# Block products for every gate and query, and the short state-space products ahead of them

## The chip, the cores and the metric

The kernel runs on one core of one Trainium2 chip. The metric is the device time of one execution in microseconds, the median of several runs.

## The reference

One step of a one-layer decoder on 576 rows: 512 of a prompt and 8 sequences of 8 sample tokens. All arithmetic is f32. What matters here is the combined input projection of the normed rows `h` and the state-space branch:

```python
z = h @ w_in
u, q, kvc, kvs, kvw, g_nsa, g_a, g_b = jnp.split(z, cuts, axis=-1)
y_ssm, ssm_state = s5_scan(u, h0, lam_re, lam_im, log_dt, b_re, b_im, c_re, c_im, d_skip)
zg = jax.nn.gelu(y_ssm)
glu = zg * jax.nn.sigmoid(zg @ w_glu + b_glu)
...
merged = jax.nn.sigmoid(g_a) * a_br + jax.nn.sigmoid(g_b) * b_br
# s5_scan: 32 groups of 16 channels, 64 complex states each
h = associative_scan((a_bar, b_bar @ u)) + a_cum * h0
y = (h.real @ c_re - h.imag @ c_im) + d_skip * u        # the last term is the skip product
```

Attention (`nsa_attention`), the output projection, sixteen experts and a gated embedding follow; the change leaves them alone.

## The kernel before

Features lie on the partitions. `hT` holds the normed rows turned, 8 tiles of 128 features by 576 rows; a product of 128 output features takes 8 matmuls for each half of the rows (288 columns). PSUM has eight banks; jobs take six of them in turn, in the order that `make_plan` writes down. `begin(key)` on TensorE waits until the job six places earlier has been emptied; `take` and `empty` on VectorE or ScalarE read a bank and free it. Each engine runs its own program in order, and semaphores tie them.

The stretch that the change touches runs on TensorE in this order: key and value products (`kv`), gate 0 in the straight form (`gate_products`, 32 matmuls for `g_a` and `g_b`), the turned inputs (`x`), half of gate 1, the transposes `vt`, the taps `k` of the state-space convolution, the other half of gate 1, the drive products `d`, eight query products, then gates 2 to 6 as block products, the state-space outputs `y`, gate 7, and the products of the gated unit.

A block product (`gate_sum_products`) makes the four quarters (two weight halves by two row halves) from seven half-size products of 4 matmuls each, 28 in all, with sums of inputs ahead and sums of outputs behind. VectorE makes the row sums `s_gate` once and two weight sums in `t1_gate` and `t2_gate` for each product (`weight_sums`), and adds partial results (`add_gate_parts`); ScalarE copies partial results from PSUM before TensorE adds the next part to the same bank, takes the tanh, and writes the gates to DRAM in two writes of 288 KB (`gates_by_features`, semaphores `tg_out`). The stage buffers are `stage_a` in the `vt` area and `stage_b` in `gluT`.

Between these, VectorE walks the states: `spread`, its work space, is the second half of `gluT`; seven steps inside the blocks, seven over the blocks, and four `carried_into` calls; then the final states, which signal `walked`, for which the `y` products wait. GpSimd multiplies `uc` by the skip weights (line 1067).

SP issues nearly all loads and stores in one queue, in program order: the gate weights `g1`, the sixteen loads of the query weights (line 776), the new key and value outputs (825 to 831), a 2 MB copy of the window cache from DRAM to DRAM (833), a small write `gate_rows` and, after its landing, sixteen reads back (838 to 845), the taps' writes (850, semaphores `k_out`), the eight reads that lay them out as `w_toep` (855), then `g2`, `glu`, `g3`. The taps come from `ks`, which shares `raw` with the weight sums.

## Time and profile before

| | us |
|---|---|
| median of 3 runs (783.44 to 785.08) | 784.72 |
| the profiled execution | 783.84 |
| its span, first to last instruction | 782.0 |
| TensorE busy in the span | 753.1 |
| VectorE, ScalarE, GpSimd busy | 380.0, 201.7, 101.2 |
| mean granted TensorE clock | 0.997 |

The profile is one execution with every instruction's start and duration. The chain of work that ended last is followed back from the last instruction: it names at each step what the next had waited for. A timeline line gives start, duration (of several merged instructions, from the first start to the last end), engine, source line, operation, output and inputs, shape and count; in brackets the idle time before it and what ended it. Records of f32 matmuls come two for a matmul of the code, those of transposes one for one. Times of the chain leave out the overlap of pipelined matmuls, so its starts lie 0.1 to 0.2 us behind those of the timeline.

### The profile page before, as it was taken

The numbers are of one execution on the slowest core, as the hardware profiler recorded it, in microseconds if no ns is written. First come the engines' busy times: TensorE is split into PE (matmuls) and PEld (weight loads), VectorE is DVE, ScalarE is ACT, GpSimd is POOL, SyncE is SP. The second block draws the span as 40 slices with busy tenths as digits, with TensorE's granted clock in tenths as the row PEclk, the third lists the DMA queues.
The fourth block names the chain that finished last, engine by engine and source line by source line (L and its number), as shares of the span: only waits on it lengthen the run. The fifth ranks groups of instructions, "written<-read, shape, count | busy, mean of one in ns | idle before, by whom it ended". The sixth has DMA issues, their size and how long they took to land.

```text
span 782.0 us, 13225 instructions
## 1 busy us (share of the span) xinstructions
PE 753.1 (96%) x5200; PEld 483.8 (62%) x5200; DVE 380.0 (49%) x853; ACT 201.7 (26%) x478; POOL 101.2 (13%) x154
## 2 busy tenths in 40 slices
PE   8999999999999999988999999999999999998995
PEld 5455588777778787655566774445656565553442
DVE  3279522997323224656645578435631211214866
ACT  3010212112223355455434100144111111123223
POOL 3000006000000011234520100011210110015002
PEclk9999999999999999999999999999999999999998
DMA  9640393750573359400011487013899999996002
GB/s 323 169 129 0 99 296 142 78 159 31 169 117 53 111 183 270 126 1 1 1 70 55 126 294 289 0 41 130 330 407 410 415 419 415 417 368 198 19 15 107
DMA packets 81160, 136.49 MB, mean 175 GB/s; under 512 B 33798, under 2 KB 57418, under 8 KB 76882
## 3 DMA queue, kind: packets, MB, share of 16 engines
q1 hardware_dynamic: 64572, 110.14, 42.5%
q0 software_dynamic: 3728, 13.38, 5.0%
q10 hardware_dynamic: 12798, 12.12, 4.6%
q8 instruction: 42, 0.69, 0.4%
q14 instruction: 20, 0.16, 0.1%
HBM read 116.52 MB, written 21.19 MB: 176 GB/s over the span
## 4 chain that ended last, share of the span: by engine, by line
PE 81%; DMA 9%; DVE 4%; ACT 3%; issue 1%; POOL 0%; SPq 0%; DVEq 0%; POOLq 0%; ACTq 0%
PE ps L1221 24%; PE ps L1313 10%; PE ps L1687 6%; PE ps L1935 6%; PE ps L1482 4%; PE ps L1819 4%; PE ps L1228 3%; PE ps L1807 3%; DMA merged<-in_w_exp_down 3%; DMA w_slot<-in_w_exp_down 3%; PE ps L1851 2%; PE ps L1568 2%; PE ps L1516 2%; PE ps L1549 2%; DMA wgu<-expert_rows,pos_i 1%
## 5 line engine op out<-in xcount | busy, mean ns | idle before, releaser
L1221 PE MATMUL ps<-w_slot,hT 128*128 128x396 f32 (+1 forms) x176 | 64.0, 523 | 0.3 <-DVE hT L2011 0.3
L1221 PE MATMUL ps<-hT,w_slot 128*128 128x288 f32 x256 | 63.1, 407 | 0.0
L1221 PEld LDWEIGHTS ps<-hT,w_slot 128*128 128x128 f32 x256 | 48.3, 190 | 13.9 <-issue 0.8
L3025 DVE SCALAR_TENSOR_TENSOR th<-th,ps 128x256 f32<-128x256 f32 x12 | 5.1, 421 | 102.9 <-ACT th L2281 102.9
L1221 PEld LDWEIGHTS ps<-w_slot,hT 128*128 128x128 f32 x176 | 33.1, 190 | 28.6 <-issue 10.0
L1819 PE MATMUL ps<-w_slot,hT 128*32 128x256 f32 x544 | 49.7, 380 | 0.0
L1313 PE MATMUL ps<-hT,w_slot 128*128 128x288 f32 x144 | 37.3, 407 | 0.0
L1482 PE MATMUL ps<-qg,w_slot 128*128 128x288 f32 x128 | 35.9, 414 | 0.0
L2762 DVE TENSOR_REDUCE nm_p<-ps 128x2 f32<-128x256 f32 (+3 forms) x32 | 24.9, 818 | 16.9 <-PE ps L1516 16.8
L1819 PEld LDWEIGHTS ps<-w_slot,hT 128*32 128x32 f32 x544 | 26.3, 110 | 10.0 <-issue 2.3
L1090 POOL TENSOR_TENSOR hT<-hT,w_p 128x512 f32<-128x512 f32 (+3 forms) x11 | 25.1, 2283 | 53.9 <-DVE w_p L2393 53.9
L1313 PEld LDWEIGHTS ps<-hT,w_slot 128*128 128x128 f32 x144 | 27.3, 190 | 7.6 <-issue 0.2
L1221 PE MATMUL ps<-onsaT,w_slot 128*128 128x288 f32 x128 | 31.2, 406 | 0.0
L1807 PE MATMUL ps<-wgu,hT 128*128 128x256 f32 x128 | 28.9, 382 | 0.9 <-DVE hT L2393 0.9
L2183 ACT ACTIVATE hT<-ps,nm_p 128x128 f32<-128x128 f32 (+3 forms) x44 | 22.5, 524 | 23.3 <-DVE nm_p L2762 23.3
L2034 ACT ACTIVATE hT<-ps 128x512 f32<-128x512 f32 (+1 forms) x14 | 7.2, 554 | 82.7 <-PE ps L1730 71.0
L1221 PEld LDWEIGHTS ps<-onsaT,w_slot 128*128 128x128 f32 x128 | 24.3, 190 | 6.7
L1819 PE MATMUL ps<-wgu,hT 128*32 128x256 f32 x352 | 28.4, 379 | 0.0
L1807 PEld LDWEIGHTS ps<-wgu,hT 128*128 128x128 f32 x128 | 23.9, 190 | 6.7 <-issue 2.5
L2393 DVE TENSOR_TENSOR qg<-qg,ps 128x288 f32<-128x288 f32 x18 | 8.2, 455 | 39.6 <-PE ps L1313 39.5
L1482 PEld LDWEIGHTS ps<-qg,w_slot 128*128 128x128 f32 x128 | 22.6, 190 | 7.3 <-issue 2.8
L1851 PE MATMUL ps<-merged,actT 128*32 128x512 f32 x160 | 25.4, 595 | 0.5 <-ACT actT L2285 0.5
(515 smaller groups left out, 1395.6 us busy)
## 6 DMA issues: line engine op xcount, KB each, us to landing
w_slot<-in_w_in SPq DMA_DIRECT2D x10, 1024.0 KB, 8.6
merged<-in_w_exp_down SPq DMA_DIRECT2D x10, 1024.0 KB, 16.0
wgu<-in_w_exp_gate SPq DMA_DIRECT2D x8, 1024.0 KB, 13.5
wgu<-in_w_exp_up SPq DMA_DIRECT2D x8, 1024.0 KB, 15.6
w_slot<-in_w_exp_gate SPq DMA_DIRECT2D x8, 1024.0 KB, 12.9
w_slot<-in_w_exp_up SPq DMA_DIRECT2D x8, 1024.0 KB, 15.1
w_slot<-in_w_exp_down SPq DMA_DIRECT2D x6, 1024.0 KB, 14.3
expert_rows<-onsaT ACTq DMA_DIRECT2D x12, 512.0 KB, 8.5
```

Source lines behind the costliest of these rows:

```text
L1090: pool.tensor_tensor(p4, p4, w_p[:, i].rearrange("p a b -> p (a b)").unsqueeze(2).broadcast_to([P, 4, n]), ALU.mult).then_inc(pr_scaled, 1)
L1221: ins = pe.matmul(out, a, b, start=(n == 0), stop=(n == len(pairs) - 1))
L1228: ins = pe.matmul(out[64 * c:64 * c + 64, 0:n], a, b[c], start=(k == 0), stop=(k == len(pairs) - 1))
L1313: ins = pe.matmul(o[:, 0:HALF], weights[:, k], rows[:, k], start=(first and k == 0), stop=(k == 3), skip_group_check=True)
L1482: ins = pe.matmul(o[:, 0:HALF], wk("so", D, 0, 4)[:, j, P * m:P * m + P], gluT[:, j, HALF * h:HALF * h + HALF], start=(j == 0), stop=(j == 3))
L1687: ins = pe.matmul(o, rows[:, k], weights[:, k], start=(k == 0 and i in (1, 2, 5)), stop=(k == 3), skip_group_check=True)
L1807: ins = pe.matmul(ps[:, 2 + u, FF * w:FF * w + FF], hgT[:, u, k], w0[:, w, k], start=(k == 0), stop=(k == KD - 1))
L1819: ins = pe.matmul(ps[g:g + 32, 2 + u, FF * w:FF * w + FF], hgT[:, u, k, g:g + 32], gate_up_slot(l)[:, w, k], start=(k == 0), stop=(k == KD ...
L1851: ins = pe.matmul(ps[g:g + 32, 4 + c, :], actT[:, u, f, g:g + 32], down_slot(l)[:, f, 512 * c:512 * c + 512], start=(f == 0), stop=(f == 1))
L1935: ins = pe.matmul(o, rows[:, k], weights[:, k], start=(k == 0 and i in (1, 2, 5)), stop=(k == 3), skip_group_check=True)
L2183: ins = act.activation(probs[i % PBUFS][:, (2 * c + kh) * n:(2 * c + kh) * n + n], ps[:, 2 * (at % 2) + kh, 0:n], ACT.Exp, bias=nm_p[:, at ...
L2762: dve.tensor_reduce(nm_p[:, at], ps[:, 2 * (at % 2):2 * (at % 2) + 2, 0:n], axis=X, op=ALU.max, negate=True).then_inc(pr_max, 1)
```

## The change

`SUMS` lists ten block products: gate 0, two query pairs, then gates 1 to 7; the straight forms go. A query pair is two heads' columns as the two weight halves; ScalarE evicts its quarters with the scale, straight into `qT`. Behind the key and value products TensorE now makes `vt` at once, the first four matmuls of gate 0 in a seventh bank (`bank`, `begin`), then `x`, `k` and `d`, then the other 24 matmuls of gate 0 (with its second part made early), then the rest in order of `SUMS`. ScalarE empties all `vt` banks. The taps `ks` move from `raw` to the columns of query heads 2 and 3, and ScalarE waits for `k_out` before it evicts the second query pair. `spread` moves to the first half of `gluT`, and VectorE waits for the landing of gate 0's two writes before it uses it. VectorE's walk is cut into pieces between `add_parts` and `weight_sums`, and VectorE makes the skip product behind `walked`. SP's program keeps its order; weight slots are freed by the new products. The diff, cut to its core (the bodies of what is removed stand in the listing above; `weight_sums` keeps its body):

```diff
+SUMS = [("g", 0), ("q", 0), ("q", 1)] + [("g", m) for m in range(1, KD)]
+LAST_SUM = len(SUMS) - 1
...
+    for i in range(8):
+        p.add(("vt", i), "act")
...
-            ks = raw[:].rearrange("p (u g n) -> p u g n", u=2, g=4)
+            ks = flat(qT)[:, 2 * ROWS:2 * ROWS + 1024].rearrange("p (u g n) -> p u g n", u=2, g=4)
...
+            if key == ("gA", 0):
+                return ps[:, RING, :]
...
-        def gate_quarters(m):
...
+        def quarters(n):
...
+            kind, m = SUMS[n]
+            if kind == "q":
+                w = wk("q", 512)
+                return [w[:, 4 * (i % 2):4 * (i % 2) + 4, P * (2 * m + i // 2):P * (2 * m + i // 2) + P] for i in range(4)]
...
+        def corners(n):
+            kind, m = SUMS[n]
+            if kind == "q":
+                return (qT[:, 2 * m, 0:HALF], qT[:, 2 * m + 1, 0:HALF], qT[:, 2 * m, HALF:ROWS], qT[:, 2 * m + 1, HALF:ROWS])
+            early, late = stage_b[:, 2 * m % 4], stage_b[:, (2 * m + 1) % 4]
+            return early[:, 0], early[:, 1], late[:, 0], late[:, 1]
...
 
-            pool.wait_ge(pe_done, PLAN.done(("x", 4)))
-            pool.wait_ge(par_ld, PARS)
-            pool.tensor_tensor(uc, uc, d_b[:].unsqueeze(1).broadcast_to([NCH, CH, SSM_W]), ALU.mult).then_inc(ud_made, 1)
...
-            pool.wait_ge(*emptied(("q", 3, 1)))
+            pool.wait_ge(*emptied(("gA", SUMS.index(("q", 1)))))
+            pool.wait_ge(gate_added, SUMS.index(("q", 1)) + 1)
...
-            def gate_sum_products(m):
...
+            def part(o, weights, rows, first):
+                for k in range(4):
+                    ins = pe.matmul(o[:, 0:HALF], weights[:, k], rows[:, k], start=(first and k == 0), stop=(k == 3), skip_group_check=True)
+                return ins
+            def first_part(n):
+                pe.wait_ge(*sums_loaded(n))
+                part(begin(("gA", n)), quarters(n)[0], hT[:, 0:4, 0:HALF], True).then_inc(gate_parts, 1)
+            def sum_products(n):
...
+                b11, b21, b12, b22 = quarters(n)
+                if n:
+                    first_part(n)
+                else:
+                    finish(part(begin(("gB", n)), b21, hT[:, 4:8, lo], True))
+                a = bank(("gA", n))
+                c = begin(("gC", n))
...
                 part(a, t2_gate, s_gate[:, 1], False).then_inc(gate_parts, 1)
-                finish(part(begin(("gB", m)), b21, hT[:, 4:8, lo], True))
-                pe.wait_ge(gate_copied, 3 * j + 3)
+                if n:
+                    finish(part(begin(("gB", n)), b21, hT[:, 4:8, lo], True))
+                pe.wait_ge(gate_copied, 3 * n + 3)
...
-                pe.wait_ge(gate_added, j + 1)
-                pe.wait_ge(t_made, 4 * j + 4)
...
-            for m in range(KD_A):
-                gate_products(m)
+            pe.wait_ge(v_made, 1)
+            for i in range(8):
+                o = begin(("vt", i))
+                for j in range(4):
+                    q = 4 * i + j
+                    ins = pe.transpose(o[:, P * j:P * j + P], vn[:, q // 2, q % 2], ident[:])
+                finish(ins)
+            first_part(0)
             pe.wait_ge(ucg_made, 1)
             for i in range(5):
                 o = begin(("x", i))
                 for j, g in enumerate(range(7 * i, min(7 * i + 7, NG))):
                     ins = pe.transpose(o[:, NCH * j:NCH * j + NCH], ucg[:, g], ident[0:NCH, 0:NCH])
-                finish(ins)
...
-            gate_products(KD_A, (0,))
-            for i in range(8):
-                o = begin(("vt", i))
-                for j in range(4):
-                    q = 4 * i + j
-                    ins = pe.transpose(o[:, P * j:P * j + P], vn[:, q // 2, q % 2], ident[:])
                 finish(ins)
...
-            gate_products(KD_A, (1,))
...
-            pe.wait_ge(*w_need["q"])
-            for m in range(GQA):
-                for h in range(2):
-                    query_products(m, h)
-            for m in range(KD_S, KD - 1):
-                gate_sum_products(m)
+            for n in range(LAST_SUM):
+                sum_products(n)
...
-            gate_sum_products(KD - 1)
+            sum_products(LAST_SUM)
...
+            for i in range(8):
+                o = take(("vt", i))
+                copy(None, vt[:, 4 * i:4 * i + 4].rearrange("p a b -> p (a b)"), o)
+            for i in (1, 3):
...
-            def take_gates(m, stage, halves=(0, 1)):
...
-            def take_gate_sums(m):
...
-            for m in range(KD_A):
-                take_gates(m, stage_a)
...
-            take_gates(KD_A, stage_b, (0,))
...
-            take_gates(KD_A, stage_b, (1,))
...
-            for m in range(GQA):
-                for h in range(2):
-                    take_query(m, h)
-            for m in range(KD_S, KD - 1):
-                take_gate_sums(m)
+            def take_sums(n):
...
+                if kind == "q":
+                    if m:
+                        for u in range(2):
+                            act.wait_ge(k_out[u], 16 * 4)
+                    for i, (dst, key) in enumerate(((c11, "gA"), (c22, "gC"), (c12, "gA"))):
+                        act.wait_ge(gate_parts, 4 * n + (i + 1))
+                        act.activation(dst, bank((key, n))[:, 0:HALF], ACT.Copy, scale=SCALE).then_inc(gate_copied, 1)
+                    o = take(("gA", n))
+                    empty(act.activation(c21, o[:, 0:HALF], ACT.Copy, scale=SCALE))
+                    return
+                for b in (2 * m, 2 * m + 1):
+                    if gates_out(b % 4, b):
+                        act.wait_ge(tg_out[b % 4], 16 * gates_out(b % 4, b))
+                if m == 2:
+                    act.wait_ge(blocks_walked, 1)
...
+                act.wait_ge(gate_shaped, 3 * m + 3)
+                act.dma_start(tg_dram[m][:, :, 0:HALF], stage_b[:, 2 * m % 4]).then_inc(tg_out[2 * m % 4], 16)
+                o = take(("gA", n))
+                empty(act.activation(c21, o[:, 0:HALF], ACT.Tanh, scale=0.5))
+                act.wait_ge(*emptied(("gA", n)))
+                act.dma_start(tg_dram[m][:, :, HALF:ROWS], stage_b[:, (2 * m + 1) % 4]).then_inc(tg_out[(2 * m + 1) % 4], 16)
+            for n in range(LAST_SUM):
+                take_sums(n)
 
...
+            def weight_sums(n):
+                b11, b21, b12, b22 = quarters(n)
...
+            def add_parts(n):
+                def add(part, o):
+                    if SUMS[n][0] == "q":
+                        return dve.scalar_tensor_tensor(part, o[:, 0:HALF], SCALE, part, ALU.mult, ALU.add)
+                    return tt(part, part, o[:, 0:HALF], ALU.add)
+                c11, c12, c21, c22 = corners(n)
+                b21 = quarters(n)[1]
+                dve.wait_ge(gate_copied, 3 * n + 1)
+                empty(add(c11, take(("gB", n))))
+                tt(b21, b21, t2_gate, ALU.subtract).then_inc(t_made, 1)
+                dve.wait_ge(gate_copied, 3 * n + 2)
+                dve.wait_ge(gate_parts, 4 * n + 4)
+                add(c22, bank(("gA", n))).then_inc(gate_added, 1)
+                dve.wait_ge(gate_copied, 3 * n + 3)
+                empty(add(c12, take(("gC", n))))
+            weight_sums(0)
...
+            o = take(("k", 1))
+            empty(dve.tensor_copy(ks[:, 1].rearrange("p g n -> p (g n)"), o))
+            dve.wait_ge(gates_made, NT)
+            dve.tensor_scalar(tgate[:, 0:4], tgate[:, 0:4], 1.0, None, ALU.add).then_inc(gates_made, 1)
+            dve.tensor_scalar(tgate[0:64, 4], tgate[0:64, 4], 1.0, None, ALU.add).then_inc(gates_made, 1)
+            dve.wait_ge(*emptied(("h0",)))
+            for i in range(1, 6, 2):
+                take_drive(take, empty, i, lambda d, s: dve.tensor_copy(d, s))
+            a11, a12, a21, a22 = hT[:, 0:4, 0:HALF], hT[:, 4:8, 0:HALF], hT[:, 0:4, HALF:ROWS], hT[:, 4:8, HALF:ROWS]
+            tt(s_gate[:, 0], a21, a22, ALU.add).then_inc(sums_made, 1)
...
+            add_parts(0)
+            weight_sums(1)
...
-            for b in range(2 * KD_A):
-                dve.wait_ge(tg_out[b], 16 * gates_out(b, 2 * KD_A))
...
-            for b in (2, 3):
-                dve.wait_ge(tg_out[b], 16 * gates_out(b, 2 * KD_S))
-            spread = flat(gluT)[:, 4 * HALF:8 * HALF]
+            for b in range(2):
+                dve.wait_ge(tg_out[b], 16)
+            spread = flat(gluT)[:, 0:4 * HALF]
...
-            for j in range(1, CH):
+            def walk_in_blocks(j):
...
-            for u in range(2):
-                dve.wait_ge(k_out[u], 16 * 4)
-            weight_sums(KD_S)
-            link(dve.tensor_scalar(walk[:, 0, 0], pq[:, CH - 1, 0], 1.0, None, ALU.mult))
+            for j in (1, 2):
+                walk_in_blocks(j)
+            add_parts(1)
+            weight_sums(2)
+            for j in (3, 4, 5):
+                walk_in_blocks(j)
+            add_parts(2)
+            weight_sums(3)
+            for j in (6, 7):
+                walk_in_blocks(j)
+            dve.tensor_scalar(walk[:, 0, 0], pq[:, CH - 1, 0], 1.0, None, ALU.mult).then_inc(blocks_walked, 1)
             link(dve.tensor_scalar(walk[:, 0, 1], pq[:, CH - 1, 0], 1.0, None, ALU.mult))
...
-            for m in range(2):
-                for q in range(2):
-                    carried_into(2 * m + q)
-                add_gate_parts(KD_S + m)
-                weight_sums(KD_S + m + 1)
+            for b in (1, 2, 3):
+                walk_over_blocks(b)
+            add_parts(3)
+            weight_sums(4)
+            for b in (4, 5, 6, 7):
+                walk_over_blocks(b)
+            add_parts(4)
+            weight_sums(5)
+            for q in (0, 1):
+                carried_into(q)
+            add_parts(5)
+            weight_sums(6)
+            for q in (2, 3):
+                carried_into(q)
+            add_parts(6)
+            weight_sums(7)
...
-            for m in range(KD_S + 2, KD - 1):
-                add_gate_parts(m)
-                weight_sums(m + 1)
-            dve.wait_ge(ud_made, 1)
+            link(tt(uc, uc, d_b[:].unsqueeze(1).broadcast_to([NCH, CH, SSM_W]), ALU.mult))
+            for n in range(7, LAST_SUM):
+                add_parts(n)
+                weight_sums(n + 1)
...
```

## Rows read from the trace of the kernel before

**Rows 1.** The page, busy us and share of the span of each engine.

```profile
PE 753.1 (96%) x5200; PEld 483.8 (62%) x5200; DVE 380.0 (49%) x853; ACT 201.7 (26%) x478; POOL 101.2 (13%) x154
```

**Rows 2.** Chain of work that ended last: start us, us, work, records.

```profile
93.88 15.72 PE ps L1221 x64
109.60 2.01 PE ps L1340 x32
...
119.42 3.49 PE ps L1351 x32
122.91 1.96 PE ps L1360 x128
...
132.83 4.15 PE ps L1373 x128
...
168.22 67.90 PE ps L1313 x280
236.12 1.75 PE ps L1389 x16
```

**Rows 3.** Timeline of SP's DMA issues: start us, us, line, out<-in.

```profile
94.97 14.63 SPq L776 DMA_DIRECT2D w_slot<-in_w_in  x16
...
119.05 0.82 SPq L833 DMA_DIRECT2D out<-in_cache_win_kv  x1
...
145.05 7.23 SPq L855 DMA_DIRECT2D vn<-kernel_taps  x8
```

**Rows 4.** Timeline of ScalarE, a gate write's issue, first eviction of gate 2.

```profile
119.90 0.54 ACTq L2086 DMA_DIRECT2D gates_by_features<-qg  x1
...
170.28 0.41 ACT L2097 ACTIVATE qg<-ps 128x288 f32<-128x288 f32 x1 [1.61 <-PE ps L1313]
```

**Rows 5.** DMA issues, 40:300, then 119:133 us: KB, us to landing.

```profile
w_slot<-in_w_in SPq DMA_DIRECT2D x16, 128.0 KB, 3.7
...
gates_by_features<-qg ACTq DMA_DIRECT2D x1, 288.0 KB, 13.1
...
gate_rows<-tgate SPq DMA_DIRECT2D x1, 6.0 KB, 12.7
```

**Rows 6.** Line 2105's six gate writes from 180.9 us on, to landing.

```profile
DMA to landing us min/median/max: 2.5/2.6/4.1
```

**Rows 7.** Timeline of VectorE, 84 to 200 us.

```profile
84.68 2.56 DVE L2522 SCALAR_TENSOR_TENSOR gm<-gm,uc 128x2304 f32<-128x2304 f32 x1
...
137.45 1.35 DVE L2393 TENSOR_TENSOR bbar_vt<-hT 128x1152 f32<-128x1152 f32 x1
...
142.77 0.17 DVE L2611 TENSOR_SCALAR walk<-pw 128x16 f32<-128x16 f32 x1
...
143.59 1.28 DVE L2393 TENSOR_TENSOR qg<-walk,hst 128x128 f32<-128x128 f32 x4
...
160.70 0.69 DVE L2393 TENSOR_TENSOR raw<-w_slot 128x512 f32<-128x512 f32 x1
...
163.59 0.41 DVE L2393 TENSOR_TENSOR walk<-walk,hst 128x32 f32<-128x32 f32 x3
...
170.03 0.90 DVE L2393 TENSOR_TENSOR cst<-pwr,hst 128x196 f32<-128x196 f32 x2
...
176.93 0.46 DVE L2393 TENSOR_TENSOR qg<-qg,ps 128x288 f32<-128x288 f32 x1
...
195.96 0.42 DVE L2665 TENSOR_TENSOR cst<-hst,pw 128x144 f32<-128x144 f32 x1
```

**Rows 8.** Timeline of TensorE, first and last work of the span.

```profile
1.95 4.10 PE L1239 MATMUL ps<-ident 128*128 128x128 f32 x18 [1.95 <-POOL ident_b L1038]
...
769.70 3.60 PE L1935 MATMUL ps<-merged,hT 128*128 128x512 f32 x8
```

**Rows 9.** Windows: stretch, us, busy by engine, granted clock (1.00 full), DMA.

```profile
778.00:782.00 4.00, 0.00 (x0) 0.00 (x0) 1.41 (x2) 0.00 (x0) 0.09 (x1) 0.50 0.68 262
```

**Rows 10.** Timeline of GpSimd, the skip product.

```profile
126.47 8.87 POOL L1067 TENSOR_TENSOR uc<-uc,d_b 72x4096 f32<-72x4096 f32 x1
```

More of the change, by code:

```diff
@@ L235, with gate_sums, last_of @@
 COMPRESSED = {("pre", 0): 1, ("kc", 0): 2, ("vcp", 0): 3, ("vcs", 0): 4}
-KD_A = 1
-def gate_jobs(p, m, halves=(0, 1)):
-    for h in halves:
-        for w in ("ga", "gb"):
-            p.add((w, m, h), "act")
-KD_S = KD_A + 1
-def gate_sums(p, m):
-    p.add(("gB", m), "dve")
-    p.add(("gC", m), "dve")
-    p.add(("gA", m), "act")
+SUMS = [("g", 0), ("q", 0), ("q", 1)] + [("g", m) for m in range(1, KD)]
+LAST_SUM = len(SUMS) - 1
+def gate_sums(p, n):
+    p.add(("gB", n), "dve")
+    p.add(("gC", n), "dve")
+    p.add(("gA", n), "act")
+def last_of(*pairs):
+    return ("gA", max(SUMS.index(pair) for pair in pairs))
 def gates_out(buf, n):
@@ L1210, in begin @@
             def begin(key):
-                if PLAN.at[key] >= RING:
+                if PLAN.at[key] >= RING and key != ("gA", 0):
                     pe.wait_ge(*freed(key))
@@ L1303, in gate_sum_products @@
-            def gate_sum_products(m):
-                j = m - KD_S
-                lo, hi = slice(0, HALF), slice(HALF, ROWS)
-                b11, b21, b12, b22 = gate_quarters(m)
-                pe.wait_ge(*w_need[f"g{m // 2}"])
-                def part(o, weights, rows, first):
-                    for k in range(4):
-                        ins = pe.matmul(o[:, 0:HALF], weights[:, k], rows[:, k], start=(first and k == 0), stop=(k == 3), skip_group_check=True)
-                    return ins
-                a = begin(("gA", m))
-                part(a, b11, hT[:, 0:4, lo], True).then_inc(gate_parts, 1)
-                c = begin(("gC", m))
+            def part(o, weights, rows, first):
+                for k in range(4):
+                    ins = pe.matmul(o[:, 0:HALF], weights[:, k], rows[:, k], start=(first and k == 0), stop=(k == 3), skip_group_check=True)
+                return ins
@@ L2121, in _ @@
-            for i in range(0, 8, 2):
-                o = take(("vt", i))
-                copy(None, vt[:, 4 * i:4 * i + 4].rearrange("p a b -> p (a b)"), o)
             o = take(("k", 0))
             copy(None, ks[:, 0].rearrange("p g n -> p (g n)"), o)
-            take_gates(KD_A, stage_b, (1,))
             act.wait_ge(*emptied(("h0",)))
@@ L2136, in _ @@
+            for n in range(LAST_SUM):
+                take_sums(n)
             for i in range(8):
@@ L2577, in add_gate_parts @@
-            def add_gate_parts(m):
-                j = m - KD_S
-                early, late = stage_b[:, 2 * m % 4], stage_b[:, (2 * m + 1) % 4]
-                b21 = gate_quarters(m)[1]
-                dve.wait_ge(gate_copied, 3 * j + 1)
-                o = take(("gB", m))
-                empty(tt(early[:, 0], early[:, 0], o[:, 0:HALF], ALU.add))
-                tt(b21, b21, t2_gate, ALU.subtract).then_inc(t_made, 1)
-                dve.wait_ge(gate_copied, 3 * j + 2)
-                dve.wait_ge(gate_parts, 4 * j + 4)
-                tt(late[:, 1], late[:, 1], bank(("gA", m))[:, 0:HALF], ALU.add).then_inc(gate_added, 1)
-                dve.wait_ge(gate_copied, 3 * j + 3)
-                o = take(("gC", m))
-                empty(tt(early[:, 1], early[:, 1], o[:, 0:HALF], ALU.add))
```

152 lines of the change are left out of this document (48 added, 104 removed).

## The prediction

> **What bounds the kernel now.** I read the page's busy shares first: TensorE is busy for 96% of the span, no other engine for half of it [rows 1]. Then the chain of work that ended last: from 93.88 us to the skip-and-state products at 236.12 us it is TensorE alone, one product behind the other with no wait between them [rows 2]. So a matmul taken out of this stretch is worth its full pitch, as long as nothing else comes late. Last I read the queues that feed the stretch, because they have idle covers today that the change removes: SP's queue, the transfers, VectorE [rows 3 to 7].
>
> **What is taken out.** A 128x288 matmul of the code leaves two records; the five block products between 168.22 and 236.12 are 280 records in 67.90 us, 0.2425 us a record, 0.485 us a matmul, 13.58 us for a product of 28 matmuls [rows 2]. The straight form needs 32 for the same outputs. Gates 0 and 1 and two pairs of queries change form: 4 x 4 = 16 matmuls, 16 x 0.485 = 7.76 us off TensorE's path. That is all that leaves it; transposes, taps and drive products only move.
>
> **TensorE's new order, step by step.** Key and value products end at 93.88. The `vt` transposes follow (3.49 us), then the first four matmuls of pair 0 (1.94), the `x` transposes (2.01), taps (1.96), drive (4.15) [rows 2]: the drive ends at 107.43. ScalarE empties all eight `vt` banks; its evictions stay ahead of TensorE, so I cost this at nothing (cover: the six-bank ring; without it 0.6 us a bank). `weight_sums(0)`, three operations of 0.69 us [rows 7], runs on VectorE while that waits for `uc`: nothing. Pair 0 has 24 matmuls left (11.64 us), and it made B early, so between its third and fourth block nothing covers ScalarE's copy of the sum: copy start 0.12 us behind the matmuls, 0.41 us long [rows 2, 4], so a bubble of 0.6 us (bounds 0.5 and 0.8). Pair 1, the first query pair, starts at 107.43 + 11.64 + 0.6 = 119.67. The row sums (four of 1.35 us, begun some 0.5 us after the drive) each land just before their block. Query weights are issued from 94.97 to 109.6 and land 3.7 us later [rows 3, 5], before 118, when VectorE first wants them. With no other wait pair 2 would start at 119.67 + 13.58 = 133.25 and `y` at 133.25 + 7 x 13.58 = 228.3, 7.8 us early: the straight matmuls run a trifle slower than the others (15.72 / 32 = 0.491 us [rows 2]), and that pays for the bubble.
>
> **The wait that replaces it.** The state walk uses `spread` as its work space, and that moves to `stage_b` 0 and 1, where pair 0's gates are staged. So VectorE, before the walk, waits until both of pair 0's gate writes have landed. The first is issued at about 118.9, the second when pair 0 is done and its tanh taken, 119.67 + 0.6 = 120.25. Behind this wait on VectorE stand the walk's set-up (0.82 us: 142.77 to 143.59), two of seven block steps (17.11 / 7 = 2.444 each, 4.89), and then `add_parts(1)` (0.46 + 0.69 + 0.46 = 1.6) [rows 7]; TensorE's last block of pair 1, at 119.67 + 11.64 = 131.31, waits for its result.
>
> When do the writes land? A gate write that has the transfer engines to itself lands after 2.6 us [rows 6]. But at 119.05 SP issues the 2 MB copy of the window cache, and a gate write issued at 119.90 landed 13.1 us later, at 133.0; SP's own tiny `gate_rows` write behind the copy took 12.7 us [rows 3 to 5]. Pair 0's writes are issued into the same place. Today nobody waits for that landing. Terms: two writes then stand behind the copy instead of one (0 to 1.4 us more, the second being issued 1.35 us after the first; I take 0.8), and SP reaches the copy earlier, as one 288 KB gate write no longer disturbs the loads of the query weights (0 to 2.6 us, what such a write takes alone [rows 6]; I take 1.0). Landing: 133.0 + 0.8 - 1.0 = 132.8, bounds 130.4 and 134.4. The result for TensorE is there at 132.8 + 0.82 + 4.89 + 1.6 = 140.1: TensorE idles for 8.8 us. Its last block takes 1.94; pair 2 starts at 142.05, and `y` at 142.05 + 95.06 = 237.1, 1.0 us later than the 236.12 of before (bounds -1.4 and +2.6).
>
> **A second wait of the same size stands behind it.** The taps move to the place of query columns 2 and 3, so ScalarE's first eviction of pair 2 waits until all taps are written. SP issues those writes only after the `gate_rows` round trip and is past their landing at 145.05 [rows 3]; 144.1 with my 1.0 us. TensorE's third block of pair 2 needs that eviction, 0.5 us later: 144.6, against 142.05 + 3.88 = 145.9. So it costs nothing more, but with the first wait gone it would hold pair 2 as if it had started at 140.7: alone nearly the same price. The two waits have one root, the window copy ahead of them.
>
> **The clock.** TensorE's last matmuls before the end of the span run 3.60 us from 769.70; from 778 us on the granted clock is 0.50, that is 1.2 GHz [rows 8, 9]. So an idle stretch of 4.5 to 5 us brought the lower level; 8.8 us is longer. At the start 18 transposes took 4.10 us, 0.228 each, where the `vt` transposes of the same size take 3.49 / 32 = 0.109 [rows 2, 8]: the first 4.1 us of work went at half pace, a loss of 2.05 us. I add 2.1 (bounds 0 and 2.1). The page "TensorE: Matmul & The Clock Gate" of the Trainium skill, section "Part 1: The HAM clock gate", has idleness lower the clock anywhere in a kernel; no row here shows it in the middle of one.
>
> **What I cost at nothing, and where it would show.** Each later product of 13.58 us leaves VectorE some 9.3 us between `weight_sums` and the next `add_parts`. Three block steps are 7.3; two block steps, four small copies and three steps over blocks (6.44 / 7 = 0.92 each) are 8.5; two `carried_into` are 6.9 (170.03 to 176.93) [rows 7]. All fit, the second by 0.8 us. The skip product on VectorE, 72x4096, is not in the trace: from the 128x2304 operation of 2.56 us it is 4.5, and GpSimd's own 8.87 [rows 7, 10] is the upper bound; behind the final-state work (eight operations, the first of 0.42 us [rows 7], so at most 3.4) it fits pair 7's gap at 4.5, and would cost some 3 us at 8.87. I take 4.5, the same engine's row. Later weight loads (`g2`, `glu`, `g3`) get their slots one to three products ahead of need, 13.58 us each. Everything behind `y` keeps its order and moves with it.
>
> **Sum.** The profiled execution took 783.84 us (span 782.0). 783.84 + 1.0 + 2.1 = 786.9. Its time lies 0.9 below the median of 784.72, so against the median: 787.8, rounded to 787.7.
>
> **Rivals.** (a) Faster: both transfers are there in time and all 7.8 us stay, 776.9. It decides at TensorE's last block of pair 1: the gate writes landed by 131.31 - 7.3 = 124.0 and the taps by 136.6; the landings of before say 133.0 and 145.05 [rows 3, 5]. For it speaks the 2.6 us of an undisturbed write; against it, that SP's order is untouched. Chance 0.12. (b) The stall without the price of the clock, or with little of it: 784.72 + 1.0 = 785.7. For it: granted clock 1.00 through all the small gaps of before. Chance 0.17. (c) The write gets its turns between the pieces of the copy, lands in about half of the 13.1 us, at 126.8, and pair 2 waits for the taps instead, as from 140.7: 784.7 - 0.3, and up to 2.1 for the clock, 784.4 to 786.5. The page "DMA: Bandwidth & Descriptors" of the Trainium skill, section "Queues, rings and completion order", says that an engine goes round its queues packet by packet, with several descriptors to a packet; by that the write should need few turns. The 13.1 us speak against it. Chance 0.10. (d) As forecast, and VectorE's pieces also overrun a gap, above all pair 3's with 0.8 us to spare or pair 7's with the skip product: 2.5 us more, 790.2 (a step over blocks too many is 0.9, the skip product at its upper bound 3). Chance 0.08. The forecast keeps 0.53.
>
> **How the numbers follow.** Predicted: 787.7. With the bounds of landing and clock the forecast's own range is 783.3 to 789.4. Leaving out (a) and the upper end of (d) puts the range at 783.8 to 790.2. A measurement of this kernel tells 0.2%, 1.6 us, from no change: below 783.15 is (a), 0.12; within 1.6 us are (b) and half of (c), and little of the forecast's lower end, 0.24; above are the rest, 0.64.
>
> **What would show it.** Right: in the changed kernel's TensorE waits one gap of 6 to 9 us ahead of a block product near 131, put down to VectorE; VectorE idle from about 123 to 132, released by a transfer of the gates; a stretch of granted clock at 0.5 near 136 to 144; `y` at about 239. If `y` stands near 229 and no gap is there, (a); a gap put down to ScalarE near 137 to 145 is (c). A gap elsewhere in 93 to 120 would mean that I missed a wait in the new short products. If SP's window copy is issued over 5 us earlier than 119, the argument falls.

## The result and the profile after

The changed kernel takes 790.67 us (median of 7 runs, 788.45 to 791.89), beside 784.72 us for the kernel before on the same chip (median of 7, one of them at 981.56): a ratio of 1.008, interval 1.006 to 1.010. The profiled execution took 791.47 us. The sign is that of the forecast; the size, +5.95 us, is about twice the +3.0 that was forecast, and 0.5 us above the upper end of the range.

The page, busy us and share of each engine, answers to [rows 1]. TensorE does 1.8 us less work and the span is 7.6 us longer, so time was added in which it does nothing or goes slowly.

```profile
PE 751.3 (95%) x5168; PEld 480.9 (61%) x5168; DVE 397.0 (50%) x878; ACT 205.9 (26%) x488; POOL 94.0 (12%) x153
```

The chain of work that ended last (start us, us, what) is no longer TensorE alone as in [rows 2]. It goes through a transfer of the gates and through VectorE's walk before it comes back to TensorE.

```profile
121.41 12.45 DMA gates_by_features<-qg
...
133.99 0.18 DVE walk L2595
...
140.71 0.38 DVE qg L2531
...
141.13 99.64 PE ps L1304 x400
240.77 1.75 PE ps L1386 x16
```

`y` (the last line) stands at 240.77, 4.65 us later than before. The waits of TensorE from 85 to 300 us (engine, line, what it waited for: us, times, longest) have one large entry; those of VectorE from 119 to 145 us say what was behind it.

```profile
PE ps L1304 <- DVE qg L2531: 8.6, 1, 8.6
...
PE ps L1374 <- issue: 0.4, 1, 0.4
```

```profile
DVE walk L2595 <- DMA gates_by_features<-qg: 9.6, 1, 9.6
```

SP's timeline answers to [rows 3]. The window copy goes out at 119.00, where it was at 119.05 before; `gate_rows` behind it has landed at 132.69, and the taps only then go out.

```profile
94.94 16.50 SPq L786 DMA_DIRECT2D w_slot<-in_w_in  x16
...
119.00 0.82 SPq L843 DMA_DIRECT2D out<-in_cache_win_kv  x1
119.88 0.49 SPq L848 DMA_DIRECT2D gate_rows<-tgate  x1
132.69 5.45 SPq L855 DMA_DIRECT2D tgate_s<-gate_rows  x16
138.19 5.13 SPq L860 DMA_DIRECT2D kernel_taps<-qg  x8
```

ScalarE's timeline, for [rows 4]: the two gate writes that VectorE waits for, and its first eviction of query pair 2, which may not start before the taps have landed. By then they have: what ended ScalarE's wait is TensorE.

```profile
120.06 0.61 ACTq L2114 DMA_DIRECT2D gates_by_features<-qg  x1
...
121.41 0.52 ACTq L2118 DMA_DIRECT2D gates_by_features<-qg  x1
...
147.77 0.41 ACT L2095 ACTIVATE qg<-ps 128x288 f32<-128x288 f32 x1 [1.98 <-PE ps L1304]
```

TensorE's timeline around the gap, and the windows over it (stretch, length, busy us of PE, PEld, DVE, ACT, POOL, granted clock, DMA share, GB/s). The 16 records behind the gap take 6.52 us, 16 ahead of it 4.04: 2.48 us more. The granted clock is 1.00 while TensorE works, falls within the gap (0.84 over 133 to 137 us) and is 0.50, that is 1.2 GHz, to its end and into the work that follows.

```profile
128.53 4.04 PE L1304 MATMUL ps<-bbar_vt,w_slot 128*128 128x288 f32 x16
141.13 6.52 PE L1304 MATMUL ps<-hT,w_slot 128*128 128x288 f32 x16 [8.56 <-DVE qg L2531]
```

```profile
129.00:133.00 4.00, 3.57 (x15) 2.47 (x13) 0.00 (x0) 0.00 (x0) 0.00 (x0) 1.00 0.16 54
133.00:137.00 4.00, 0.00 (x0) 0.00 (x0) 2.81 (x10) 0.00 (x0) 0.00 (x0) 0.84 0.10 17
137.00:141.00 4.00, 0.00 (x0) 0.00 (x0) 3.86 (x11) 0.00 (x0) 0.00 (x0) 0.50 0.15 22
141.00:145.00 4.00, 3.87 (x8) 2.87 (x9) 3.90 (x10) 0.00 (x0) 0.00 (x0) 0.50 0.25 49
```

So much was forecast in kind. Not forecast is a second stretch at 0.50, in the attention stage, where before keeps 1.00. From `y` to the end of the span it is 548.8 us here (789.6 - 240.77) and 545.9 before (782.0 - 236.12): 2.9 us. The windows, and TensorE's timeline just ahead:

```profile
363.00:367.00 4.00, 2.40 (x12) 1.30 (x13) 1.52 (x5) 1.07 (x4) 2.06 (x1) 0.68 0.00 0
367.00:371.00 4.00, 4.00 (x18) 2.29 (x16) 2.61 (x3) 1.58 (x5) 0.69 (x1) 0.50 0.00 0
```

```profile
362.09 1.10 PE L1496 MATMUL ps<-kcbd,qg 128*128 128x64 f32 x8 [0.72 <-ACT hT L2169]
363.71 0.28 PE L1507 MATMUL ps<-causal,ident_b 128*128 128x128 bf16 x2 [0.51 <-ACT hT L2169]
365.08 0.40 PE L1507 MATMUL ps<-causal,ident_b 128*128 128x128 bf16 x2 [1.08 <-ACT pc L2161]
365.40 2.93 PE L1513 MATMUL ps<-kt,qg 64*128 64x384 f32 x8
```

Before has the same three idle spots at the same products, and its eight score products behind them take 1.56 us, not 2.93; a window and two lines of its timeline:

```profile
358.00:362.00 4.00, 2.58 (x17) 1.51 (x18) 2.50 (x7) 0.69 (x3) 2.44 (x1) 1.00 0.00 0
```

```profile
359.70 0.29 PE L1510 MATMUL ps<-causal,ident_b 128*128 128x128 bf16 x2 [1.08 <-ACT pc L2175]
359.92 1.56 PE L1516 MATMUL ps<-kt,qg 64*128 64x384 f32 x8
```

The questions for the experiments: are the landing and the taps' wait the whole of the first loss; is the clock behind the gap its own price; and does the loss behind `y` belong to the change?

### The profile page after: what moved, and what is told of

Its sections match the earlier page's. It is cut to its first block, busy times and chain, and to the rows that moved or that the text cites. A ratio compares the mean times of both kernels' runs of the same rounds, so it can differ in the third digit from the quotient of the medians.

```text
span 789.6 us, 13225 instructions
## 1 busy us (share of the span) xinstructions
PE 751.3 (95%) x5168; PEld 480.9 (61%) x5168; DVE 397.0 (50%) x878; ACT 205.9 (26%) x488; POOL 94.0 (12%) x153
## 4 chain that ended last, share of the span: by engine, by line
PE 80%; DMA 10%; DVE 5%; ACT 3%; issue 2%; DVEq 0%; POOL 0%; ACTq 0%; POOLq 0%; SPq 0%
PE ps L1304 16%; PE ps L1228 16%; PE ps L1684 6%; PE ps L1932 6%; PE ps L1479 4%; PE ps L1816 4%; PE ps L1235 3%; PE ps L1804 3%; DMA merged<-in_w_exp_down 3%; DMA w_slot<-in_w_exp_down 3%; PE ps L1848 2%; PE ps L1565 2%; PE ps L1513 2%; PE ps L1546 2%; DMA gates_by_features<-qg 2%
## 5 line engine op out<-in xcount | busy, mean ns | idle before, releaser
L1304 PE MATMUL ps<-hT,w_slot 128*128 128x288 f32 x240 | 64.5, 419 | 8.6 <-DVE qg L2531 8.6
L1304 PEld LDWEIGHTS ps<-hT,w_slot 128*128 128x128 f32 x240 | 46.8, 197 | 22.3 <-DVE qg L2531 9.0
L1304 PE MATMUL ps<-bbar_vt,w_slot 128*128 128x288 f32 x160 | 40.5, 407 | 0.5 <-ACT qg L2106 0.5
L1304 PE MATMUL ps<-bbar_vt,raw 128*128 128x288 f32 x160 | 40.4, 406 | 0.0
L1304 PEld LDWEIGHTS ps<-bbar_vt,w_slot 128*128 128x128 f32 x160 | 30.3, 190 | 9.3 <-ACT qg L2106 1.0
L1304 PEld LDWEIGHTS ps<-bbar_vt,raw 128*128 128x128 f32 x160 | 30.3, 190 | 8.5 <-issue 0.2
L2379 DVE TENSOR_TENSOR qg<-qg,ps 128x288 f32<-128x288 f32 x24 | 10.9, 454 | 37.6 <-PE ps L1304 37.5
```

The source lines that it names most:

```text
L1304: ins = pe.matmul(o[:, 0:HALF], weights[:, k], rows[:, k], start=(first and k == 0), stop=(k == 3), skip_group_check=True)
```

## The experiments

**Taking the two waits away, singly and together.** The walk's scratch and the taps get columns of their own, and the wait goes with its cause. The expectations call the new places a dead tile, which they are not: in these three kernels they lie over a part of `u`, the input of the skip product, so the skip term comes out changed; every instruction and every transfer is still there. own_scratch has the first half of the edit, own_taps the second, own_both the whole.

```diff
-            for b in range(2):
-                dve.wait_ge(tg_out[b], 16)
-            spread = flat(gluT)[:, 0:4 * HALF]
+            spread = tmp_g[:, 1024:1024 + 4 * NS * (NPC // CH)]
...
-            ks = flat(qT)[:, 2 * ROWS:2 * ROWS + 1024].rearrange("p (u g n) -> p u g n", u=2, g=4)
+            ks = tmp_g[:, 0:1024].rearrange("p (u g n) -> p u g n", u=2, g=4)
...
-                    if m:
-                        for u in range(2):
-                            act.wait_ge(k_out[u], 16 * 4)
```

> The changed kernel, with the block walk's scratch in a dead tile of its own, so that VectorE no longer waits for pair 0's gate writes to land; ScalarE's wait for the taps at pair 2 stays. Theory (the landing behind the window copy costs the first stall, and the taps' wait of the same size stands behind it): the 8.6 us gap after pair 1's sixth block goes, and PE stops instead in pair 2, until ScalarE has the taps' landing at about 145 us; y starts at 237 to 239 instead of 240.8, the time is 787 to 790. Rival (the landing is the whole of the stall): y at about 230, time 779 to 782. Rival (VectorE's walk is too long by itself, the wait only hides it): the gap stays, 790 to 791.

> The changed kernel, with the taps in a dead tile of their own, so that ScalarE doesn't wait for their write before query pair 2; VectorE's wait for the gate writes stays. Theory: the first gap of 8.6 us stays as it is, nothing else waited there, y at 240 to 241, time 789 to 791. Rival (the taps bind as well behind the first gap): y 1 to 3 us earlier, time 787 to 789.

> The changed kernel with both tiles apart: neither wait is left. Theory: no gap over 1 us on PE between 94 and 228 us, no stretch at 0.50 there, y at 228 to 230, so 10.8 to 12.8 us ahead of the changed kernel: 777 to 780. Rival (the block form costs VectorE or PE more than its 16 matmuls fewer save): y at 235 or later, time 784 to 787.

Measured: own_scratch 788.75 us (786.26 to 791.61, 10 runs), `y` at 238.51. own_taps 788.54 (785.33 to 793.59, 10 runs), `y` at 240.93. own_both 779.68 (776.60 to 782.34, 10 runs; ratio to before 0.993, 0.991 to 0.995), `y` at 229.87 and no gap over 0.7 us. In own_scratch TensorE's waits and ScalarE's timeline show the second wait where the first was:

```profile
PE ps L1304 <- ACT qg L2095: 5.7, 1, 5.7
```

```profile
144.18 0.71 ACT L2095 ACTIVATE qg<-ps 128x288 f32<-128x288 f32 x2 [8.69 <-DMA kernel_taps<-qg]
```

Each wait alone can go and some 2 us are won at most; with both gone, about 11 us are. The second wait stands ready where the first is taken away, as theory had it. own_taps is 2.1 us under the changed kernel's first median, in the range of its rival, although its trace has the first gap (8.0 us) and `y` no earlier: the 2.1 us lie inside the scatter of its runs, of which more below.

**The common root.** Both waits stay; SP's window copy is issued behind the Toeplitz loads instead of ahead of `gate_rows`.

```diff
-            sp.dma_start(o_win_s[0, :, 0:PAST]..., I["cache_win_kv"]...).then_inc(outs, 16)
...
             for t in range(CH):
                 sp.dma_start(wt[GRP * t:GRP * t + GRP, :, GRP * t:P], ...)
+            sp.dma_start(o_win_s[0, :, 0:PAST]..., I["cache_win_kv"]...).then_inc(outs, 16)
             load_weights("g2")
```

> The changed kernel with both waits in place, but SP issues the window cache's copy (2 MB, DRAM to DRAM) behind the loads of the Toeplitz blocks instead of ahead of the gate rows. Theory (the copy is what the gate writes, the gate rows and so the taps stand behind): the two gate writes land 3 to 5 us after their issue instead of 12.7, VectorE's idle stretch shrinks from 9.6 to about 2 us, the taps land before 135, y at 228 to 231, time 777 to 781. Rival (the writes are slow by themselves, by their shape or the query loads): landing stays over 10 us and the time at 789 to 791.

Measured: 781.35 us (779.81 to 783.59, 10 runs; ratio 0.996, 0.994 to 0.998), 0.35 above the range expected; `y` at 230.90. VectorE still waits 1.2 us for the gate writes and TensorE 0.2 for VectorE. The issues of 119 to 124 us (KB each, median us to landing), first of the changed kernel, then of copy_last, and copy_last's SP timeline:

```profile
gates_by_features<-qg ACTq DMA_DIRECT2D x2, 288.0 KB, 12.7
```

```profile
gates_by_features<-qg ACTq DMA_DIRECT2D x2, 288.0 KB, 3.3
```

```profile
118.43 0.46 SPq L846 DMA_DIRECT2D gate_rows<-tgate  x1
120.10 5.73 SPq L853 DMA_DIRECT2D tgate_s<-gate_rows  x16
125.87 5.15 SPq L858 DMA_DIRECT2D kernel_taps<-qg  x8
```

The same two writes, issued at the same place, land in 3.3 us without the copy and in 12.7 with it; `gate_rows` is back 1.7 us after its issue, not 12.8, and the taps go out 12.3 us earlier. One transfer stood ahead of both waits.

How it held the writes up can be read from the changed kernel's transfers (queue: packets, MB, share of the 16 transfer engines). Queue q10 is ScalarE's with the two gate writes, q1 is SP's with the copy. The stretches are 121 to 124, 124 to 131 and 131 to 134 us:

```profile
q1 hardware_dynamic: 49, 0.59, 46.4%
q10 hardware_dynamic: 255, 0.28, 25.7%
```

```profile
q1 hardware_dynamic: 16, 1.05, 40.1%
q10 hardware_dynamic: 33, 0.04, 1.8%
```

```profile
q10 hardware_dynamic: 256, 0.28, 25.8%
```

Half of the bytes of the writes move at once, next to nothing for 7 us, and then the other half. The single packets in the trace show why. The copy is 32 packets of 64 KB, eight at a time in four rounds from 120.6 to 131.9 us, and each packet starts where one of the round before it has ended. So it kept eight of the 16 engines, four pieces on each; that is read from the times, for the trace does not name the engine of a packet. The landings agree: each write is marked landed 16 times, and of the first gate write's marks eight stand at 122.5 and eight at 132.9 to 133.1, of `gate_rows` eight at 121.5 and eight at 132.5 to 132.7. Between the later pieces of the copy the eight held-up engines did take gate packets, but one each, of 1152 bytes against 65536: eight start at 126.0 to 126.4 and eight at 128.4 to 128.9.

So rival (c) is out by its outcome, the landing in half the time, and not by its premise. The writes did get turns between the pieces, and a turn was worth too little. The page "DMA: Bandwidth & Descriptors" of the Trainium skill, section "Queues, rings and completion order", has an engine change queues only at the end of a packet, which holds several descriptors. The trace agrees that queues take turns; here each turn was one packet as the profile counts them, and whether that is the page's packet no run shows.

**The price of the clock.** The stall stays; TensorE is given 60 transposes of the identity into an unused bank, just ahead of the wait.

```diff
+                if n == 1:
+                    keep_busy(60)
                 pe.wait_ge(gate_added, n + 1)
```

> The changed kernel with 60 transposes of the identity into an unused bank, issued by TensorE in pair 1 just ahead of the wait in which it idled for 8.6 us. The stall itself stays. Theory (the idle stretch brings the clock down, and that costs about 2.5 us behind it): TensorE idles under 2 us, no stretch at 0.50 between 130 and 150 us, y at 238.0 to 239.0 instead of 240.8, time 787.5 to 789 where the changed kernel had 790.7. Rival (the clock falls for another reason, or the blocks behind the gap are slow by their waits for VectorE): 0.50 is seen again from about 136 us, y at 240.5 or later, 790 to 792.

Measured: 786.85 us (784.91 to 790.43, 10 runs; ratio 1.001, 0.9995 to 1.003), 0.65 below the range expected; `y` at 237.95. TensorE's timeline:

```profile
132.70 6.71 PE L1246 MATMUL ps<-ident 128*128 128x128 f32 x60
140.68 4.15 PE L1304 MATMUL ps<-hT,w_slot 128*128 128x288 f32 x16 [1.27 <-DVE qg L2533]
```

The granted clock stays at 1.00 through all of 130 to 150 us, the 16 records take 4.15 us instead of 6.52, and `y` comes 2.8 us earlier, of which 0.45 is the earlier end of the wait (140.68 against 141.13). So idleness brought the clock down, and in the first profiled execution of the changed kernel that cost 2.4 us. The page "TensorE: Matmul & The Clock Gate" of the Trainium skill, section "Part 1: The HAM clock gate", which lets idleness lower the clock anywhere, holds in the middle of this kernel.

The price is not a fixed one. The two other traces with the first wait, changed_again and own_taps, have the same 16 records behind a gap of 6.79 and of 7.98 us:

```profile
139.95 5.53 PE L1304 MATMUL ps<-hT,w_slot 128*128 128x288 f32 x16 [6.79 <-DVE qg L2531]
```

```profile
140.86 6.95 PE L1304 MATMUL ps<-hT,w_slot 128*128 128x288 f32 x16 [7.98 <-DVE qg L2528]
```

Against the 4.15 us of gap_filled that is 1.4 and 2.8 us.

**The loss behind `y`.** The changed kernel once more, unchanged:

> The changed kernel as it is, once more, with its runs beside those of the kernel before on the same chip. Theory (the part of the loss that arises behind y is a stretch at 0.50 in the attention stage that comes and goes from run to run in both kernels): median 789.5 to 791, best run about 788; the gap of 8 to 9 us and the stretch at 0.50 behind it are there in the trace, and where the attention stage keeps its clock, the distance from y to the end equals that of before within 0.5 us. Rival (the change itself slows the attention stage): the distance from y to the end is 3 us longer in every trace.

Measured: 789.50 us (786.46 to 792.88, 5 runs; ratio 1.007, 1.004 to 1.010); the profiled run, the best where about 788 was expected, took 786.46, `y` at 238.60, behind a gap of 6.8 us. Here the attention stage keeps its clock, with the same three idle spots:

```profile
359.83 1.10 PE L1496 MATMUL ps<-kcbd,qg 128*128 128x64 f32 x8 [0.72 <-ACT hT L2169]
361.45 0.28 PE L1507 MATMUL ps<-causal,ident_b 128*128 128x128 bf16 x2 [0.51 <-ACT hT L2169]
362.82 0.28 PE L1507 MATMUL ps<-causal,ident_b 128*128 128x128 bf16 x2 [1.08 <-ACT pc L2161]
363.04 1.56 PE L1513 MATMUL ps<-kt,qg 64*128 64x384 f32 x8
```

From `y` to the end it is 546.0 us, as before's 545.9. All traces together, each worked out as above, with the place behind `y` where the windows show a granted clock of 0.50 ahead of the last 10 us:

| kernel | `y`, us | `y` to end, us | 0.50 near, us |
|---|---|---|---|
| before | 236.12 | 545.9 | none |
| changed | 240.77 | 548.8 | 365 |
| changed_again | 238.60 | 546.0 | none |
| own_scratch | 238.51 | 548.6 | 713 |
| own_taps | 240.93 | 550.8 | 365, 717 |
| own_both | 229.87 | 546.1 | none |
| copy_last | 230.90 | 547.6 | 356 |
| gap_filled | 237.95 | 550.7 | 361 |
| neither_wait | 230.14 | 551.1 | 354, 706 |
| attention_filled | 230.11 | 546.6 | none |
| first_part_split | 229.95 | 550.5 | 340, 357, 705 |
| before_filled | 236.09 | 547.2 | 708 |
| all_together | 230.11 | 545.9 | none |

Without such a stretch the way from `y` to the end is 545.9 to 546.6 us in every kernel, with the change or without; with one or more it is 1.3 to 5.2 us longer. So what differs behind `y` is the stretches, not the change's work. That they come without the change too is shown by before_filled (near 708), and before's own runs beside changed_again fit it: 782.4 us at a mean granted clock of 0.996, 783.1 at 0.998, 787.8 at 0.993, 787.5 at 0.991, though a mean names no place and one run at 0.998 took 785.2. Nor is it seen that the change brings them more often: own_both's ten runs have a median clock of 0.995, before's 31 on the same chip 0.994.

**Filling the idle spots of attention.** First the whole computation without the two waits: the walk's scratch in columns that nothing else uses, and the pairs in the order gate 0, query 0, gate 1, query 1, so that the taps have landed when they are overwritten.

```diff
-SUMS = [("g", 0), ("q", 0), ("q", 1)] + [("g", m) for m in range(1, KD)]
+SUMS = [("g", 0), ("q", 0), ("g", 1), ("q", 1)] + [("g", m) for m in range(2, KD)]
...
-            turned = spread[:, 0:2 * NS * NB]...
-            crossed = spread[:, 2 * NS * NB:4 * NS * NB]...
+            turned = uc_t[:, CH * SSM_W:CH * SSM_W + 2 * NS * NB]...
+            crossed = xg_t[:, NG * NCH:NG * NCH + 2 * NS * NB]...
```

> The whole computation without the two waits: the walk's scratch lies in columns that nothing uses, so that VectorE waits for no gate write, and the pairs go gate 0, query 0, gate 1, query 1, so that the pair that overwrites the taps comes a pair later than their landing. Theory: as own_both, y at 229 to 231, no stretch at 0.50 before y, 777 to 780 with a median of 779.5. Rival (gate pair 1 ahead of query pair 1 brings a new wait, for weights or for the taps again): a PE gap of several us between 145 and 165, 782 to 786.

Then this kernel, and before, with transposes into a free bank ahead of the three waits (4, 3 and 7 as printed in attention_filled; 6, 4 and 9 in before_filled and in all_together):

```diff
+            def fill(n):
+                pe.wait_ge(pr_taken, 1)
+                for _ in range(n):
+                    pe.transpose(ps[:, 6, 0:P], ident[:], ident[:])
...
                 elif what == "cs":
                     at = SLOT_OF["c", i]
+                    if i == 2:
+                        fill(4)
...
+                        if i == 11:
+                            fill(3 if k == 0 else 7)
                         if at >= 2:
                             pe.wait_ge(pr_exp, at - 1)
```

> neither_wait with 4, 3 and 7 transposes of the identity ahead of three waits of the attention stage (for the scores of the third block of rows and its first causal masks), where TensorE idles 0.72, 0.51 and 1.08 us in every kernel traced so far, and behind which three of six traces show a stretch at 0.50. Theory (the drop that some runs show starts at these three places): the mean clock is 0.997 or more in nearly every run, the runs lie within 2 us of each other, median 776.5 to 778. Rival (the drops have other places, or depend on something else): clocks spread from 0.991 to 0.998 and times over 5 us as in the other kernels, median as neither_wait.

> The kernel before, with 6, 4 and 9 transposes of the identity ahead of the three waits of the attention stage. Theory (before's own runs spread from 782 to 789 by the stretch at 0.50 that starts at these waits): most runs at a mean clock of 0.995 to 0.998, median 783.0 to 784.5 where before has 785 to 786 on the same chip. Rival (the drops aren't bound to these places): spread and median as before's.

Measured: neither_wait 780.22 us (779.16 to 783.06, 6 runs), 0.2 above the range expected, `y` at 230.14, no new wait. attention_filled 778.91 (778.09 to 781.47, 6 runs, mean clocks 0.993 to 0.997) missed its 776.5 to 778: two of six runs have a clock of 0.993 and 0.994, so the small filling, which left 0.28, 0.17 and 0.32 us idle, settles nothing by itself. before_filled 783.80 (782.47 to 785.03, 12 runs; ratio 0.998, 0.997 to 0.9997), clocks 0.994 to 0.998, beside 784.80 and a spread of 782.43 to 787.84 for before on the same chip. The spread halves and the slowest runs go, so a good part of it starts at these spots. Not all: of the eleven stretches behind `y` in the unfilled traces six stand there, one near 340 and four between 705 and 717 us. These four, and the one in before_filled, stand at a fourth idle spot, where TensorE waits for VectorE ahead of the transposes of `x`, 1.66 to 3.31 us in every trace. That spot was never filled.

**TensorE's stop among the short products.** own_both starts `y` 6.25 us ahead of before, not the 7.8 of the prediction. Most of what is missing lies near 106 us: TensorE stops for 0.4 to 1.2 us in the drive products, "issue" in the waits, in the trace of the changed kernel and in the eight others that keep its order there, and in before it does not. The first four long matmuls are split, two between the taps and the drive products.

```diff
-            first_part(0)
+            o_first = begin(("gA", 0))
+            for k in range(2): pe.matmul(o_first[:, 0:HALF], quarters(0)[0][:, k], ...)
             pe.wait_ge(ucg_made, 1)
...
+            for k in range(2, 4): ins = pe.matmul(o_first[:, 0:HALF], quarters(0)[0][:, k], ...)
+            ins.then_inc(gate_parts, 1)
```

> neither_wait, with the first four matmuls of pair 0 (between the transposes of vt and x) split: two stay, two go between the taps and the drive products. Theory (TensorE's stop of 0.4 to 1.2 us in the drive products, which waits for nothing shown, comes from the 300 short products in a row there, which before had 16 long matmuls between taps and drive): the stop is under 0.3 us, and y 0.3 to 1 us earlier than in neither_wait, unless TensorE waits longer ahead of the x transposes. Rival (the stop has to do with the place in the program or with the query loads): 0.4 to 1.2 us in the drive again, y not earlier.

Measured: 778.89 us (777.46 to 782.29, 4 runs), `y` at 229.95, 0.2 earlier where 0.3 to 1 was expected. TensorE's drive products, first in neither_wait, then in first_part_split:

```profile
103.35 2.21 PE L1374 MATMUL ps<-xg,bbar_vt 128*64 128x72 f32 x62
106.54 2.34 PE L1374 MATMUL ps<-xg,bbar_vt 128*64 128x72 f32 x66 [0.98 <-issue]
```

```profile
104.00 4.70 PE L1380 MATMUL ps<-xg,bbar_vt 128*64 128x72 f32 x128
```

The stop of 0.98 us is gone, and `y` gains 0.2. The trace has a likely cause on record: a load of instructions, one packet of 16 KB on a queue of its own (kind `instruction`). In the nine traces with the stop it lands at 104.56 to 105.40 us, and TensorE starts again 1.4 to 1.7 us behind that, always after 62 of the 128 records: a stop of 0.43 us with the earliest landing, of 1.15 with the latest. In first_part_split it lands at 104.83, and by the chain the other 66 records start at 106.36, 1.5 behind it and 0.18 earlier than in neither_wait. So the split filled the wait with work and did not shorten it, which is why `y` gains no more. That the products use up instructions faster than they are loaded is the reading; no run moved the load to test it.

**All of it together.**

> neither_wait with the split first part and with 6, 4 and 9 transposes ahead of the three waits of the attention stage: y at 229.5 to 230.2, no stop in the drive products, no stretch at 0.50 between 345 and 365 us; median 777 to 778.5, lower than the 778.9 of each alone. Rival (the fillings don't hold the clock): 778.5 to 780.

Measured: 778.08 us (777.28 to 778.89, 6 runs; ratio 0.991, 0.989 to 0.993), `y` at 230.11, clocks 0.995 to 0.998. The six runs spread over 1.6 us, those of neither_wait over 3.9 and of attention_filled over 3.4. TensorE's timeline at the three spots:

```profile
350.70 0.82 PE L1492 MATMUL ps<-ident 128*128 128x128 f32 x6
...
352.52 0.61 PE L1492 MATMUL ps<-ident 128*128 128x128 f32 x4
...
353.31 1.15 PE L1492 MATMUL ps<-ident 128*128 128x128 f32 x9
```

This version is 11.4 us faster than the changed kernel (789.50) and 6.7 us faster than before (784.80), all on the same chip.

## Why the prediction was right in kind and too small

The mechanism ahead of `y` held; three terms of the sum had the wrong size. "SP reaches the copy earlier, I take 1.0" was 0.05 in the profiled execution, the price of the clock was 2.48 where 2.1 was taken, and "Everything behind `y` keeps its order and moves with it", a term of nothing, was 2.9. The last is the step that failed: without it the profiled execution would have taken 788.6 us, inside the range. For the median, 784.72 and the largest delay of `y` seen with the first wait, 4.8, make 789.5, inside it too; what goes beyond stands behind `y` or is not assigned. The runs showed in place of the nothing a way from `y` to the end that is 1.3 to 5.2 us longer in executions with a stretch at 0.50, and not in others. (The sum itself gives 787.8, not the 787.7 that was put down.)

**The 7.8 us of matmuls.** Right in kind, 1.5 too large: 6.25 us in own_both. What was wrong is the transfer of the drive's 4.15 us from before, where long products stand between taps and drive: with the stop it is 5.2 in own_both, so 1.0 of the 1.5. In the changed kernel itself this was covered, for the last block of pair 1 waited until 141.13 anyway.

**The landing.** The wait, its place and its cause were right: one gap of 8.6 us (8.8 forecast), put down to VectorE, which idled for 9.6 us for a transfer of the gates; copy_last shows the root. Mis-sized: "SP reaches the copy earlier, I take 1.0". It came at 119.00, since the issue of the query loads grew from 14.63 to 16.50 us; why, was not tried. In the nine other traces that issue it there the copy goes out between 117.66 and 118.72, 0.3 to 1.4 earlier than before, so the term of 1.0 was fair and this execution the latest of all. So the landing was at 133.86 instead of 132.8, inside its bounds; in changed_again, with the copy at 117.90, at 132.69. From landing to result VectorE took 7.2 us (7.3 forecast).

**The second wait** of the same size: as forecast, own_scratch against own_both. **VectorE's pieces**: all fit; TensorE waits for nothing between 147 and 240 us, and the skip product took 4.41 us (4.5 taken):

```profile
216.99 4.41 DVE L2379 TENSOR_TENSOR uc<-uc,d_b 72x4096 f32<-72x4096 f32 x1
```

**The clock.** 2.48 us against 2.1 taken, and beyond the bound of 2.1, which came from 18 transposes at the start of the span; over three traces it was 1.4 to 2.8, so the bound had no hold on it. The idle stretch of "4.5 to 5 us" that the prediction reads ahead of the fall is at most 4.7 by its own rows (773.30 to 778). Landing (+1.1) and clock (+0.4) together put `y` at 240.77 instead of 239.2.

**What lies behind `y`.** "Keeps its order and moves with it" was right of the order and wrong as a term: 2.9 us in the profiled execution. With it the terms add up: 786.9 + 1.6 + 2.9 = 791.4, measured 791.47. The traces put this part down to scatter and not to the change. The profile of before that carried the sum happened to have no such stretch, and the 0.9 us between it and the median stood for too little of it. An execution of the changed kernel without it took 786.46 us, against the forecast's 786.9; there the landing came at 132.69 and the clock cost 1.4, so the nearness is in part luck. The medians, +5.95 us and, beside changed_again, +4.7, leave about 1 us beside `y`'s typical delay (240.77, 240.93 and 238.60 in the three traces with the first wait) that the runs, scattered over 6 us, don't assign.

## What to carry over

A write's landing that nobody waited for is not free once a tile is moved onto its source: look up what is in the transfer queues at that moment, and move the large copy before moving the tile. A write has landed when its last engine has: here half of it was there after 2.5 us and the rest after 13. Remove one of two waits with the same root and little happens, so price them together and treat the root. Before a sum is made against one profiled execution, compare its granted clock with the clocks of the other runs: a stage with small idle spots can lose several us in one run and none in the next.

## What was not expected of the hardware

Idle spots of 0.72, 0.51 and 1.08 us, with TensorE busy between them, were followed by a granted clock of 0.50 in six of the ten traces that have them unfilled, and not in the other four, at unchanged work; the three traces with a filling kept 1.00 there. A DRAM-to-DRAM copy in pieces of 64 KB took eight engines for 11.3 us and let pass at most one packet of 1152 bytes on each between two pieces. And 64 drive matmuls that took 4.15 us behind long products stopped once for 0.4 to 1.2 us when they came straight behind 32 transposes and 64 tap products, and went on 1.4 to 1.7 us after a load of instructions had landed.
